# Order of the first transfers in a 12-stage float32 transformer kernel: weights by ACT's queue, residual in three parts, constants last

**Profile.** How to read it: one execution, slowest core, us unless ns; L and a number is a source line. 1 busy time by engine, 2 the same in 40 slices (tenths; PEclk the granted TensorE clock), 3 DMA queues, 4 the chain that set the end, 5 groups by cost and what they waited for, 6 DMA issues and landing times.

```text
span 2257.6 us, 42896 instructions
## 1 busy us (share of the span) xinstructions
PE 2220.8 (98%) x18106; PEld 2197.9 (97%) x18106; DVE 1518.7 (67%) x2539; ACT 1153.0 (51%) x1762; POOL 295.9 (13%) x291
## 2 busy tenths in 40 slices
PE   7999999999999999999999999999999999999999
PEld 7999999999999998999999999999999999999999
DVE  6655876665665686766676597665765877776763
ACT  5444465444544456544554446444545666665542
POOL 1000421520350141000000000000000323230000
PEclk9999999999999999999999999999999999999999
DMA  8455434975885542655565555554654655553653
GB/s 279 157 177 177 150 128 118 242 199 175 200 219 176 178 146 80 204 187 169 180 200 185 183 189 189 185 171 164 224 178 153 202 152 177 164 191 113 206 177 103
DMA packets 425631, 397.76 MB, mean 176 GB/s; under 512 B 15295, under 2 KB 420927, under 8 KB 425440
## 3 DMA queue, kind: packets, MB, share of 16 engines
q1 hardware_dynamic: 412240, 375.56, 52.4%
q0 software_dynamic: 13200, 19.46, 3.8%
HBM read 393.44 MB, written 9.54 MB: 179 GB/s over the span
## 4 chain that ended last, share of the span: by engine, by line
PE 93%; DVE 4%; ACT 1%; POOL 1%; issue 1%; DMA 0%; SPq 0%; DVEq 0%; ACTq 0%
PE ps L1312 29%; PE ps L1313 29%; PE ps L1314 29%; DVE t L891 2%; PE ps L1577 1%; PE ps L1598 1%; PE ps L1594 1%; PE ps L1585 1%; POOL t L550 0%; PE ps L1397 0%; DMA t<-ffn_w_gate 0%; DVE t L910 0%; ACT t L653 0%; PE ps L1425 0%; DVE t L919 0%
## 5 line engine op out<-in xcount | busy, mean ns | idle before, releaser
L1312 PE MATMUL ps<-t 128*128 128x256 f32 (+1 forms) x5696 | 1628.0, 286 | 20.7 <-DVE t L891 19.4
L1313 PE MATMUL ps<-t 128*128 128x256 f32 (+1 forms) x5696 | 1625.4, 285 | 0.0
L1314 PE MATMUL ps<-t 128*128 128x256 f32 (+1 forms) x5696 | 1620.6, 285 | 0.0
L1312 PEld LDWEIGHTS ps<-t 128*128 128x128 f32 x5696 | 1079.4, 189 | 28.9 <-issue 16.3
L1313 PEld LDWEIGHTS ps<-t 128*128 128x128 f32 x5696 | 1077.7, 189 | 1.7
L1314 PEld LDWEIGHTS ps<-t 128*128 128x128 f32 x5696 | 1078.4, 189 | 0.0
L891 DVE TENSOR_TENSOR t<-t 128x1024 fp32r<-128x1024 f32 (+1 forms) x728 | 886.2, 1230 | 176.1 <-ACT t L640 176.0
L640 ACT ACTIVATE t<-t 128x1024 fp32r<-128x1024 f32 (+1 forms) x728 | 737.7, 1029 | 305.4 <-PE ps L1314 293.8
L715 ACT ACTIVATE t<-t 128x256 fp32r<-128x256 f32 (+1 forms) x176 | 74.5, 423 | 310.5 <-DVE t L1019 310.5
L1016 DVE TENSOR_TENSOR t<-ps,t 128x256 f32<-128x256 f32 (+1 forms) x176 | 75.5, 429 | 132.5 <-PE ps L1314 132.5
L1009 DVE TENSOR_TENSOR t<-ps,t 128x256 f32<-128x256 f32 (+1 forms) x176 | 75.7, 430 | 119.8 <-PE ps L1314 118.9
(11 more groups left out here) (161 smaller groups left out, 1023.3 us busy)
## 6 DMA issues: line engine op xcount, KB each, us to landing
t<-ffn_w_in SPq DMA_DIRECT2D x88, 1024.0 KB, 5.1
t<-ffn_w_gate SPq DMA_DIRECT2D x43, 1024.0 KB, 5.4
t<-ffn_w_up SPq DMA_DIRECT2D x43, 1024.0 KB, 6.4
t<-attn_w_qkv SPq DMA_DIRECT2D x72, 512.0 KB, 3.7
t<-ffn_w_down SPq DMA_DIRECT2D x32, 1024.0 KB, 5.3
t<-ffn_w_out SPq DMA_DIRECT2D x32, 1024.0 KB, 5.3
t<-w_in SPq DMA_DIRECT2D x28, 1024.0 KB, 4.9
t<-ffn_w_down SPq DMA_DIRECT2D x16, 768.0 KB, 4.8
```

Of the source, the lines that this page charges most:

```text
L1312: pe.matmul(o, hi, xhi, start=i == 0, stop=False)
L1313: pe.matmul(o, hi, xlo, start=False, stop=False)
L1314: ins = pe.matmul(o, lo, xhi, start=False, stop=i == r.nk - 1)
```

**Timings so far.**

- median of 3 runs: 2259.06 us (2258.41 to 2259.61)
- profiled execution, its own time: 2259.39 us
- span of the profile: 2257.6 us
- PE busy: 2220.8 us, 98%
- DVE, ACT, POOL busy: 1518.7, 1153.0, 295.9 us
- chain that ended last: PE 93%, DVE 4%, ACT 1%, POOL 1%, issue 1%
- HBM traffic: 179 GB/s over the span

**Task.**

```python
def rmsnorm(x, g):
    xf = x.astype(jnp.float32)
    y = xf * lax.rsqrt(jnp.mean(xf * xf, axis=-1, keepdims=True) + EPS)
    return (y * g.astype(jnp.float32)).astype(x.dtype)

def swiglu(x, w_gate, w_up, w_down):          # 1024 x 2816, 1024 x 2816, 2816 x 1024
    return (jax.nn.silu(x @ w_gate) * (x @ w_up)) @ w_down

h = jnp.concatenate([meta, x], axis=1)
for l in range(DEPTH):
    h = h + 0.5 * swiglu(rmsnorm(h, ffn1_norm[l]), ffn1_w_gate[l], ffn1_w_up[l], ffn1_w_down[l])
    ...                                        # retention and differential attention, second swiglu
...                                            # second block: swiglu, short convolution, dilated attention
```

**Modification.**

- The first unit of weights is asked for by ACT's own queue, ahead of its table load; SyncE's loop skips it.
- The residual comes in three transfers of 2, 2 and 4 chunks: the first ahead of the second unit of weights, the other two behind that unit, ahead of the third and fourth. Each has a semaphore of its own.
- GpSimd asks for the 320 KB of square constants only once the last part of the residual has landed; PE waits for them at the norm matmul and no more at its start.
- ACT and DVE split chunks 0 and 1, then weights 0 and 1, then chunks 2 to 7, then weights 2 and 3, and then do all squares and their sums. Before, squares and sums went chunk by chunk between the splits.
- The norm matmul of stage 0 sits at chunk 5 of PE's second run and no more at chunk 2.

```diff
@@ made
             if e == 0:
-                return S[f"h{m // 4}"], 16
+                return S["h0" if m < 2 else "h1" if m < 4 else "h2"], 16
@@ SyncE
             sp.dma_start(vec[:, :], A["vec"]).then_inc(S["vec"], 16)
-            for i in range(2):
-                sp.dma_start(h[:, 4 * i:4 * i + 4, :], A["hT"][512 * i:512 * i + 512].rearrange(
-                    "(k p) t -> p k t", p=P)).then_inc(S[f"h{i}"], 16)
+            def residual(first, n, sem):
+                sp.dma_start(h[:, first:first + n, :], A["hT"][first * P:(first + n) * P].rearrange(
+                    "(k p) t -> p k t", p=P)).then_inc(S[sem], 16)
+            residual(0, 2, "h0")
             for u, (wt, r0, nk, col, n) in enumerate(plan.units):
+                if u == 0:
+                    continue
+                if u == 2:
+                    residual(2, 2, "h1")
+                    residual(4, 4, "h2")
                 if u >= NRAW:
                     w.wait_ge(S["lo"], plan.last[u - NRAW] + 1)
@@ GpSimd
             w = Waits(pool)
+            w.wait_ge(S["h2"], 16)
             pool.dma_start(square[:, :, :], A["c_square"]).then_inc(S["square"], 16)
@@ ACT
-            def chunk(e, m):
+            def high_x(e, m):
...
+            def squared(e, m):
...
+            def chunk(e, m):
+                high_x(e, m)
+                squared(e, m)
...
+            wt, r0, nk, col, n = plan.units[0]
+            act.dma_start(raw[:, 0, 0:nk, 0:n], wt[r0:r0 + nk * P, col:col + n].rearrange(
+                "(k p) n -> p k n", p=P)).then_inc(S["raw0"], 16)
             log_exp()
             w.wait_ge(S["vec"], 16)
             w.wait_ge(S["set"], 1)
+            high_x(0, 0)
+            high_x(0, 1)
+            highs(1)
+            for m in range(2, KC):
+                high_x(0, m)
+            highs(3)
             for m in range(KC):
-                chunk(0, m)
-                if m % 2:
-                    highs(m // 2)
+                squared(0, m)
             highs(NP - 1)
@@ DVE
-            def chunk(e, m):
+            def low_x(e, m):
...
+            def added(e, m):
...
+            low_x(0, 0)
+            low_x(0, 1)
+            lows(1)
+            for m in range(2, KC):
+                low_x(0, m)
+            lows(3)
             for m in range(KC):
-                chunk(0, m)
-                if m % 2 and m > 2:
-                    lows(m // 2 - 1)
+                added(0, m)
             lows(NP - 1)
@@ PE
                 w.wait_ge(S["evac"], T0[e])
+                w.wait_ge(S["square"], 16)
                 ins = pe.matmul(ps[:, 7, 0:T - c0], MEAND, acc[:, c0:T], start=True, stop=True)
...
                     project(runs[0])
-                    project(runs[1], normed(0, 2))
+                    project(runs[1], normed(0, 5))
...
-            w.wait_ge(S["square"], 16)
             stage = {FFN: ffn, MIX: mixer, CONV: conv, DIL: dilated}
```

More of the change, by code:

```diff
@@ L331 @@
 SEMS = (
-    [f"raw{i}" for i in range(NRAW)] + ["vec", "square", "h0", "h1", "init", "const", "scr", "bands", "bias0", "bias1", "out"]
+    [f"raw{i}" for i in range(NRAW)] + ["vec", "square", "h0", "h1", "h2", "init", "const", "scr", "bands", "bias0", "bias1", "out"]
     + ["hi", "lo", "mm", "evac", "set"]
@@ L653, in chunk @@
                 act.activation(placed(e, x[:, m, 0, c0:T]), hm, ACT.Copy, scale=gain(e, m)).then_inc(S["xh"], 1)
+            def squared(e, m):
+                c0 = start_of(e)
+                hm = residual(e, m, c0)
                 if m == 0:
@@ L916, in chunk @@
                                       ALU.add).then_inc(S["acc2"], 1)
+            def chunk(e, m):
+                low_x(e, m)
+                added(e, m)
             def newton(ms, r, s, sem):
```

**Forecast.** The prediction took PE to bound the kernel: 6.5 us from an earlier steady start, less 0.3 us for pace and small waits, gave 2259.06 - 6.2 = 2252.9 us, range 2251.2 to 2255.6 us.

**Effect.** Run time stayed within half a per cent, down by 0.41%.

| | before | changed |
|---|---|---|
| median | 2258.88 us (2256.65 to 2259.61, 6 runs) | 2249.47 us (2247.57 to 2250.72, 6 runs) |
| the same two kernels, measured again later | 2258.67 us (2255.48 to 2259.89, 27 runs) | 2250.84 us (2249.66 to 2252.51, 6 runs) |
| profiled execution, its own time | 2259.39 us | 2247.57 us |
| span of the profile | 2257.6 us | 2245.8 us |

The ratio is 0.9959 with a 95% interval of 0.9946 to 0.9972 in the first measurement, 0.9969 (0.9958 to 0.9981) in the second: faster by 9.4 and by 7.8 us.

What follows compares the result with a forecast made beforehand.

Steps and rivals of the forecast that it cites:

- PE bounds the kernel, so a gain at the start stays to the end: Whole span: PE follows itself nearly throughout and has no wait for some 230 us after its start, so start gains stay.
- First weights at 5.5 to 6 us, second near 7.5 us, PE's first matmul at 8.3 us, steady from 9.8 us: Kernel start: estimated landings plus 1.06 us per high part and 1.22 per low part; steady 6.5 us earlier than 16.35 us.
- One chain of transfers and splits sets the start: Until PE's steady start at 16.35 us: the chain is transfer of weights, high part, low part.
- No new wait behind the squares: Squares end near 19 us, weights 4 split by 21.5, needed near 24; other way: squares delay PE 2 us, 2260 us.
- The pace at the start: Matmuls go from 0.23 to 0.125 us 5.5 us after steady start; later costs half a us per us; 0.3 us off.
- All that is gained at the start, and nothing else, changes the time: Whole kernel: the 6.5 us gained at the start, less 0.3 us for pace and small waits, was the only change counted.

**Why the time fell further than predicted.**

The main cause of the measured gain is PE's earlier steady start, the time from which PE runs its matmuls without a pause. With the first weights, two chunks of the residual and the second weights ahead of everything else, and with both low parts made before the other six chunks and all squares, PE ran without a pause from 10.09 us and not from 16.35 us. Those 6.26 us, and some 1.1 to 1.5 us from fewer matmuls at the slow pace of the start, stood as 7.4 and 7.8 us at a landmark near 70 us (ten small matmuls in the middle of the first stage, at 73.70 us in the kernel before) in two profiles of the changed kernel. The medians fell by 9.4 us in one measurement and 7.8 us in another.

Point by point:

- **PE bounds the kernel, so a gain at the start stays to the end.** Held. No later wait of PE grew: the other waits have the same totals before and after (4.6 us for the second largest in both). In the second measurement the medians differ by 7.8 us, as the landmark does. That the two agree so closely is partly luck, as the later profile ends 9.7 us ahead of the profile of before and not 7.8.
- **First weights at 5.5 to 6 us, second near 7.5 us, PE's first matmul at 8.3 us, steady from 9.8 us.** The sum nearly held, its parts less so. It was worked out from 1.7 MB moved by 9.4 us, which is about the residual and the first weights alone; the profile has a mean of 249 GB/s up to there, some 2.3 MB, as other transfers ran beside them. The first weights landed 4.1 us after their issue at 0.74 us, sooner than forecast, and were not what ACT waited for: it waited for the two chunks until 5.76 us, and made their high parts first (0.93 us), a term that the sum did not have. PE started at 9.04 us and ran steadily from 10.09 us, 6.26 us sooner where 6.5 had been forecast.
- **One chain of transfers and splits sets the start.** Held, and it takes both. With the new transfers alone PE was steady at 14.62 us and the kernel took 2254.82 us; with the new order of splitting alone 13.58 us and 2255.27 us (the kernel before: 2258.67 us beside them). Neither gives the whole.
- **No new wait behind the squares.** Held: the fifth piece of weights was split by 20.9 us (21.5 forecast), and PE's waits for weights fell from 19.4 to 13.1 us with no new one.
- **The pace at the start: as soon after the steady start as before, and 0.3 us off for that.** This is the first step that failed. The faster pace came 3.0 us after the steady start (2.3 us in a second profile) and not 5.5 us. That was forecast as a small loss and was a gain: a slow matmul takes 0.10 us more than a fast one, and 16 and 13 ran slowly where 27 had. Six profiles, three of them of kernels that take only part of the change, give the same 0.10 us. Their first column is the pause behind the first three matmuls, in which PE waits for the second weights:

  | | third to fourth matmul, us apart | slow matmuls | steady start to landmark, us |
  |---|---|---|---|
  | kernel before | 1.98 | 27 | 57.35 |
  | new transfers alone | 1.98 | 19 | 56.51 |
  | changed kernel, first weights back in SyncE's queue | 1.97 | 22 | 56.87 |
  | new splitting alone | 1.12 | 21 | 56.72 |
  | changed kernel | 0.46 | 16 | 56.23 |
  | changed kernel, second profile | 0.46 | 13 | 55.88 |

  So the pace is worth 57.35 - 56.23 = 1.1 us in the first profile of the changed kernel and 1.5 us in the second. With extra matmuls ahead of the real ones in the changed kernel, all real ones ran fast, and the landmark came another 1.0 to 1.4 us sooner: the term is real and follows from what PE did before. What set the number of slow matmuls stays open. The two profiles with the short pause behind the first three matmuls have the fewest, but at the same pause of 1.98 us the number went from 19 to 27, a spread of 0.8 us. The Trainium skill, TensorE: Matmul & The Clock Gate, section "What's actually happening", says that the low clock is the default, that activity releases it, and that the point of the rise varies from run to run; the traces agree, with 3.0 and 2.3 us in two profiles of one program.
- **All that is gained at the start, and nothing else, changes the time.** This is the second step that failed, by leaving a term out of the sum and of the range. The profile of before had three stretches of 3.4 us at a granted clock of 0.5, at 76, 882 and 2066 us, worth some 1.3 to 1.5 us each; that of the changed kernel had none, and a later profile of the same changed kernel had two. They come behind waits of PE or thin work, their number changes from one execution to the next, and with them the distance of two kernels: 11.8 us between the first two profiles, 9.4 and 7.8 us between medians, 7.4 to 7.8 us from the start. The first measurement had executions nearly without them: its two fastest, 2247.57 and 2247.92 us, had a mean clock of 1.000, and its three at 0.998 took 2249.87 to 2250.72 us, like the second measurement (median 2250.84 us, all six at 0.998). The changed kernel thus doesn't keep them away; whether it has them less often is open, as none of the 42 executions of the kernel before whose clock is on record beside these runs had a mean above 0.999.

By the first measurement the forecast of 6.2 us was short by 3.2 us, by the second by 1.6 us. The pace is 1.4 to 1.8 us of that (0.3 taken off where 1.1 to 1.5 came on), against 0.2 us that the start gave less than forecast. That covers most or all of the second measurement; the rest of the first, 1.6 to 2.0 us, fits its executions with fewer half-clock stretches, which is read from their mean clocks and not from a profile of each.

The queue that asks for the first weights is a smaller matter. With them in SyncE's queue, behind the first two chunks, PE was steady at 11.05 us, the landmark came 1.6 to 2.0 us later, and the kernel took 2251.41 us beside 2250.84, a difference within the spread. The Trainium skill, DMA: Bandwidth & Descriptors, section "Issuing engines are not separate DMA queues", says that transfers of all issuing engines run on the same 16 DMA engines and that a second issuer saves only its issue time. The traces agree that the second queue is not a second path: with ACT's queue the chunks were there 1.4 us later (5.76 and not 4.34 us) and the second weights 1 us sooner. Bytes changed places, and a few also came sooner, as the first weights were asked for at 0.74 and not 1.65 us: over the first 7.6 us the core moved 233 and not 209 GB/s.

**What to carry to other kernels.**

A first matmul waits for the sum of what stands ahead of its operands in two orders, that of the transfers and that of the engines that prepare them; change both together, since each alone gave 1.7 and 2.8 us of the 6.3. Look at the gap behind the first few matmuls too: in one execution a wait of 1.96 us there cost its own length and then a slow stretch. For a forecast of a few us in 2,000, look in the profile for stretches of half clock behind waits, count them as a term that varies by some 1.3 to 1.5 us each, and widen the range by it.

**What the runs showed of the hardware.**

- A wait of 1.96 us, three matmuls behind 12 us in which PE had been busy all the time, was followed half a us later by a granted clock of 0.5 for 3.4 us. Another such stretch followed ten small matmuls that left PE no idle time (2.7 us busy of 2.7); in the profile of the changed kernel the same ten were followed by a granted clock of 1.00.
- Up to 12 to 22 us of a run, where no extra matmuls went ahead, the matmuls of 272 columns came every 0.227 us where they later came every 0.125 us, while the profile's granted clock read 1.00 all the time. The pace shows the low clock there, the column doesn't: in the stretches at a granted clock of 0.50 the same matmuls have the same length of 0.43 us.
